# The differences of the decays in a state-space group: formed on GpSimd instead of VectorE

## The diff under test

The loop of 16 differences of a group leaves VectorE's `s_ends` and becomes a step of the same name on GpSimd, with the same two waits. VectorE keeps the difference at the chunk's end (`tend`). The semaphore `cs_diff` shares moves from one of VectorE's to one that GpSimd already signals. Nothing else is changed: places of the steps, tiles, ScalarE's and TensorE's instructions.

```diff
-           "cs_diff": ("dti", HG), ...
+           "cs_diff": ("masked", HG * LEVELS), ...
...
             tt(tend[:], last, cscols[:, :, g * HPG:(g + 1) * HPG], ALU.subtract).then_inc(ev("tend_diff"), 1)
-            dve.wait_ge("dec", g + 1)
-            dve.wait_ge("tend_diff", g + 1)
-            for h in range(HPG):
-                for t in range(NT):
-                    ins = ts(csB[:, h, cc(t)], csB[:, h, cc(t)], cscols[:, t, g * HPG + h:g * HPG + h + 1], 0.0,
-                             ALU.subtract, ALU.min)
-                ins.then_inc(ev("cs_diff"), 1)
...
+        def step_s_ends(g):
+            pool.wait_ge("dec", g + 1)
+            pool.wait_ge("tend_diff", g + 1)
+            for h in range(HPG):
+                for t in range(NT):
+                    ins = nc.gpsimd.tensor_scalar(csB[:, h, cc(t)], csB[:, h, cc(t)],
+                                                  cscols[:, t, g * HPG + h:g * HPG + h + 1], 0.0, ALU.subtract, ALU.min)
+                ins.then_inc(ev("cs_diff"), 1)
...
-                "s_sum": step_s_sum}
+                "s_ends": step_s_ends, "s_sum": step_s_sum}
```

More of the change, by code:

```diff
@@ L57 @@
     MIX = {"cbm": ("qk_unit", 2 * HG), "xdt": ("k_used", HG), "tend_diff": ("kb", HG), "xde": ("dts", HG),
-           "cs_diff": ("dti", HG), "s_mixed": ("lt", HG), "c_decayed": ("at", HG), "s_state": ("gbe", HG),
+           "cs_diff": ("masked", HG * LEVELS), "s_mixed": ("lt", HG), "c_decayed": ("at", HG), "s_state": ("gbe", HG),
            "s_kept": ("qd", HG), "s_skip": ("gl_diff", HG), "s_gated": ("kdec", HG), "y_sq": ("vb", HG),
```

## The program it belongs to

```python
xdt = (xs * dt[..., None]).reshape(bsz, nc, q, g, r, p)
da_cs = jnp.cumsum((dt * a).reshape(bsz, nc, q, g, r), axis=2)
seg = da_cs[:, :, :, None] - da_cs[:, :, None, :]
decay = jnp.exp(jnp.where(causal[None, None, :, :, None, None], seg, -jnp.inf))
cb = jnp.einsum('bclgn,bcsgn->bclsg', cc, bc)
y_diag = jnp.einsum('bclsgr,bcsgrp->bclgrp', cb[..., None] * decay, xdt)
to_end = jnp.exp(da_cs[:, :, -1:] - da_cs)
states = jnp.einsum('bcsgn,bcsgrp->bcgrpn', bc, xdt * to_end[..., None])
```

## Where the time went without the edit

| what | value |
|---|---|
| median of 3 runs | 1530.08 us |
| the profiled execution: its time, its span | 1525.64 us, 1524.4 us |
| TensorE busy | 1416.4 us (93% of the span) |
| VectorE busy | 762.6 us (50%) |
| ScalarE busy | 529.6 us (35%) |
| GpSimd busy | 72.2 us (5%) |
| mean granted TensorE clock | 0.967 of full speed |
| the 64 differences (L1740) on VectorE | 276 to 290 ns each, from 878.0 to 1040.9 us |

### Profiler output for the unedited kernel

How to read it: one execution, slowest core, us unless ns; L and a number is a source line. 1 busy time by engine, 2 the same in 40 slices (tenths; PEclk the granted TensorE clock), 3 DMA queues, 4 the chain that set the end, 5 groups by cost and what they waited for, 6 DMA issues and landing times.

```text
span 1524.4 us, 18162 instructions
## 1 busy us (share of the span) xinstructions
PE 1416.4 (93%) x7447; PEld 1148.5 (75%) x7447; DVE 762.6 (50%) x1394; ACT 529.6 (35%) x814; POOL 72.2 (5%) x93
## 2 busy tenths in 40 slices
PE   5879998998989999999997788989999999999998
PEld 3657887787768888888876566768877777777886
DVE  3567454643544333332425685676535555554353
ACT  4341223122323323232322335325315555656231
POOL 3002101320000000000000000000000000000000
PEclk9989998999989999999998898999999999999999
DMA  9233335233204333333331322323333223332321
GB/s 348 70 83 111 98 94 148 91 115 93 83 28 125 97 97 97 97 90 101 101 90 44 95 70 74 92 56 111 87 93 97 84 83 83 98 82 70 97 83 56
DMA packets 220685, 145.34 MB, mean 95 GB/s; under 512 B 7837, under 2 KB 210834, under 8 KB 220090
## 3 DMA queue, kind: packets, MB, share of 16 engines
q1 hardware_dynamic: 217136, 133.48, 29.7%
q10 hardware_dynamic: 3466, 10.70, 2.1%
HBM read 141.98 MB, written 2.18 MB: 95 GB/s over the span
## 4 chain that ended last, share of the span: by engine, by line
PE 82%; DVE 10%; ACT 3%; SPq 2%; issue 1%; DMA 1%; POOL 0%; ACTq 0%; DVEq 0%
PE bank L715 23%; PE bank L716 22%; PE bank L717 22%; DVE w_lo L1466 2%; PE bank L991 2%; PE bank L1011 1%; PE bank L871 1%; PE bank L857 1%; PE bank L868 1%; DVE s_st L1556 1%; PE bank L1000 1%; PE bank L753 1%; SPq L658 1%; ACT w_hi L1086 1%; DVE s_csB L1740 1%
## 5 line engine op out<-in xcount | busy, mean ns | idle before, releaser
L715 PE MATMUL bank<-a_hi,w_hi 128*128 128x512 f32 (+2 forms) x1168 | 477.8, 409 | 20.5 <-DVE w_lo L1466 7.3
L716 PE MATMUL bank<-a_lo,w_hi 128*128 128x512 f32 (+2 forms) x1168 | 464.9, 398 | 0.0
L717 PE MATMUL bank<-a_hi,w_lo 128*128 128x512 f32 (+2 forms) x1168 | 464.0, 397 | 0.0
L1466 DVE TENSOR_TENSOR w_lo<-raw,w_hi 128x1024 fp32r<-128x1024 f32 (+2 forms) x202 | 242.7, 1207 | 287.9 <-ACT w_hi L1086 287.5
L715 PEld LDWEIGHTS bank<-a_hi,w_hi 128*128 128x128 f32 (+2 forms) x1168 | 224.6, 192 | 89.9 <-issue 33.1
L717 PEld LDWEIGHTS bank<-a_hi,w_lo 128*128 128x128 f32 (+2 forms) x1168 | 223.6, 191 | 50.6 <-issue 0.3
L716 PEld LDWEIGHTS bank<-a_lo,w_hi 128*128 128x128 f32 (+2 forms) x1168 | 224.2, 192 | 45.4 <-issue 0.2
L1086 ACT ACTIVATE w_hi<-raw 128x1024 fp32r<-128x1024 f32 (+2 forms) x202 | 207.2, 1035 | 109.3 <-PE bank L717 77.6
L715 PE MATMUL bank<-b_hi,w_hi 128*128 128x512 f32 x192 | 76.3, 398 | 3.2 <-DVE b_lo L1364 3.2
L716 PE MATMUL bank<-b_lo,w_hi 128*128 128x512 f32 x192 | 75.2, 392 | 0.0
L717 PE MATMUL bank<-b_hi,w_lo 128*128 128x512 f32 x192 | 75.0, 391 | 0.0
(11 more groups left out here) (344 smaller groups left out, 1708.1 us busy)
## 6 DMA issues: line engine op xcount, KB each, us to landing
raw<-in_w_in SPq DMA_DIRECT2D x100, 512.0 KB, 3.7
raw<-in_w_ada SPq DMA_DIRECT2D x32, 512.0 KB, 4.7
raw<-in_w_gate SPq DMA_DIRECT2D x22, 512.0 KB, 3.7
raw<-in_w_up SPq DMA_DIRECT2D x22, 512.0 KB, 3.7
early<-in_w_ada SPq DMA_DIRECT2D x16, 512.0 KB, 10.8
raw<-in_w_out SPq DMA_DIRECT2D x16, 512.0 KB, 4.0
raw<-in_w_down SPq DMA_DIRECT2D x16, 448.0 KB, 3.7
raw<-in_w_down SPq DMA_DIRECT2D x8, 512.0 KB, 4.0
```

The lines of the kernel that those rows point to most:

```text
L715: mm(o, hi_k, x_hi, start=t.start and first_k, stop=False)
L716: mm(o, hi_k, x_lo, start=False, stop=False)
L717: last = mm(o, lo_k, x_hi, start=False, stop=t.stop and last_k)
L1466: tt(w_lo[s][:, 0:size], raw[s][:, 0:size], w_hi[q][:, 0:size].bitcast(F32), ALU.subtract).then_inc(ev("w_split"), 1)
```

## Expected

TensorE was taken to bound the kernel as a whole, but to wait for xde in three state-space groups. 6.6 us there plus 0.4 us for the fourth group and hand-over gave 1530 + 7 = 1537 us, range 1529 to 1549 us.

## On the chip

Run time went up by 2.3%.

The changed kernel takes 1562.58 us (median of 6 runs, 1560.4 to 1567.37) against 1529.03 us of the kernel before beside it (6 runs). The ratio is 1.0226, with a 95% interval of 1.0206 to 1.0246: 33.6 us slower by the medians.

A forecast was written before the change was run, and what follows sets the result against it.

The forecast's parts named there:

- That the scaling would not start earlier: State-space groups: VectorE's queue holds at w_lo, behind w_hi and ScalarE's exponents, wherever the differences are formed; no earlier scaling.
- The cost of one difference on GpSimd: Estimated at 0.34 us from a 128x128 select: 5.4 us for a group's 16, 2.2 us more than on VectorE.
- the upper case: Each difference on GpSimd takes 0.47 us, the select's longest time; the three groups would then cost 12.8 us.
- the term for the first three groups: TensorE's wait for the scaled input xde lengthens in three of the four state-space groups, 6.6 us in all.
- The number of groups: Three of four groups lengthen TensorE's wait; the fourth shows none, 0.4 us added for it and for handing over between engines.
- The direction: The whole kernel gets slower: chance 0.63 for slower by over 0.3%, 0.29 for within 0.3%, 0.08 for faster.
- the other side: Differences under 0.20 us each on GpSimd, say 0.15 us, shorten the path 0.8 us in three groups: about 1526 us.

## Looking back

### Why the prediction was wrong in its size

**The main cause.** The kernel became 33.6 us slower (1562.58 against 1529.03 us) because the 16 differences of a group lie on the chain that TensorE waits for, and take 11.06 us there on GpSimd instead of 3.24 us on VectorE: the link is 7.82 us longer in each of the four groups. ScalarE's exponents wait for them, the split of the weights (`w_hi`) stands behind the exponents in ScalarE's queue, VectorE's part of the split (`w_lo`) waits for `w_hi`, and the scaling of the turned input stands behind `w_lo`. TensorE's wait for that scaled input grew from 15.8 to 41.6 us, by 7.7, 7.9 and 7.8 us in the first three groups. The fourth group adds 6.6 us of waits, and TensorE's own work became 8.0 us slower. With the exponents moved behind the scaling in ScalarE's order, and the differences still on GpSimd, that wait fell to 4.9 us and the kernel took 1532.51 us, 0.45% over the kernel before instead of 2.26%; that order was not run with the differences on VectorE, so how much of this return is the order's own gain stays open. With the differences on VectorE and the same amount of work run on GpSimd for nobody, it took 1529.82 us, 0.16% over. So the loss is the slower link on the chain, not GpSimd's work as such.

**That the scaling would not start earlier: right.** The prediction said that VectorE's queue holds at `w_lo` wherever the differences are formed. In the second group VectorE then stood 17.1 us at `w_lo`, waiting for `w_hi`, where it had stood 3.6 us before. VectorE got 12.7 us of busy time back and could do nothing with it.

**The cost of one difference on GpSimd: the step that failed.** It was put at 0.34 us, 2.2 us more for a group than on VectorE, with 0.47 us as the upper case, from a select over 128x128 that had taken 0.29 to 0.47 us. It takes 0.71 us, one following another every 0.69 us. So the term for the first three groups, put at 6.6 us together, measured 23.4 us of longer waits, well over the 12.8 us of the upper case. The select was another operation, and nothing in the profile showed that the two cost alike. With its width and form varied on GpSimd, beside the differences on VectorE, the operation took some 0.28 us of fixed time and 3.3 ns for each element of the row; neither the column operand (0.08 us) nor the second operation (0.11 us) explains it. No row of the profile before would have given this price: a two-input product over 128x512 on GpSimd took 1.415 us there, 2.8 ns for each element, which for 128 elements gives 0.35 us, the estimate over again. What its rows did show is that on GpSimd the time goes by the operation more than by the tile: a power over 128x4 took 1.01 us, more than twice a select over 128x128. The range was too narrow for a price borrowed from another operation. The Trainium skill, in "GPSIMD Engine Reference", section 4.1 "Engine selection", calls one-input work on GpSimd roughly line-rate. By that the differences would have cost little more than on VectorE; the trace has 0.69 us for each against 0.20 us on VectorE, and the measurement decides.

**The number of groups: wrong in part.** The fourth group had shown no wait of TensorE, and 0.4 us were put down for it and for the hand-over. But that a group shows no wait does not say how much delay it can take up, and here it was next to none: with two heads' differences on each of the two engines, which lengthened the link by only 2.6 us, TensorE waited 2.4 us in the fourth group. With all of them on GpSimd it waited 2.4 us for the scaled input and 4.2 us for a bank that ScalarE had not read out yet, and its matmuls there took 58.12 us instead of 54.14 us.

**The clock: left out of the sum.** The mean granted clock of the third and fourth group fell from 0.94 and 1.00 to 0.81 and 0.92, and TensorE's own work in the whole kernel rose from 1416.4 to 1424.4 us. The longer waits alone (30.0 us) give 1559 us from 1529.03 us. In the profiled executions, which are 36.1 us apart, these 8.0 us and 28.1 us of idle time make up the whole. In the fourth group the slow stretch follows the new waits; in the third most of it follows a wait that both kernels have, and why the clock fell there stays open.

**The direction: right; the other side: not near.** The strongest way to a faster kernel needed differences of under 0.20 us on GpSimd. They cost more than three times that. With half of the differences on VectorE and half on GpSimd at the same time, the last came 2.6 us later than with all on VectorE, and the kernel took 1536.39 us, 9.0 us over the kernel before beside it (1527.35 us).

### What to carry to other kernels

Before work is moved to an idle engine, look at who stands behind its consumer: if a third engine waits in its own queue for the result, the work stays on the path, and the engine that was freed waits as well. Take the price on the new engine from a row of the same operation, with its elements. Where there is none, another operation's row is a weak guide: here both the select on the same tile (0.29 to 0.47 us) and the product of two inputs by its elements (0.35 us) fell well short of the 0.71 us. Run the operation itself on that engine first, beside the kernel, with results that nothing waits for: here 64 of them showed the price and made the kernel only 0.16% slower. If the slower engine is to be used all the same, move the consumer back in its own queue: that took the changed kernel from 1562.58 to 1532.51 us.

### What the runs showed of the hardware

GpSimd and VectorE disturb each other, unevenly. With the differences on GpSimd and ScalarE's exponents moved behind the scaling, VectorE worked beside them. In the second group a difference that was already running when VectorE's `w_lo`, which reads two tiles in SBUF, began kept its 0.71 us; the next, started while `w_lo` ran, took 1.33 us (the timeline: start us, us, engine and line):

```profile
937.41 1.31 DVE L1468 TENSOR_TENSOR w_lo<-raw,w_hi 128x1024 fp32r<-128x1024 f32 x1 [5.39 <-ACT w_hi L1086]
937.96 1.33 POOL L1967 TENSOR_SCALAR s_csB<-s_csB,cscols 128x128 f32<-128x128 f32 x1
```

Beside `xde`, which also reads two tiles in SBUF, the same was seen (1.33 us); beside `xdt`, which reads one from PSUM, a difference took 0.71 us. VectorE paid less: this `w_lo` took 1.31 us where 1.23 us is usual in the kernel before, and `xde` 1.38 us instead of 1.23 us. The Trainium skill says in "GPSIMD Engine Reference", section 1 "Specifications", that GpSimd shares its SBUF interfaces with VectorE, and that instructions of VectorE with two SBUF inputs contend for them; the rows beside `w_lo`, `xde` and `xdt` agree. With the differences on VectorE and as many on GpSimd for nobody, GpSimd's took 0.84 to 0.88 us beside VectorE's, and VectorE's 296 ns instead of 280. In the changed kernel it did not come up: VectorE stood still while GpSimd worked, and the 64 differences took 712 to 718 ns.
